# New walks of the step plan, with shifts of single steps for each engine, in a hybrid attention layer

**Trace summary.** How to read it: one execution, slowest core, us unless ns; L and a number is a source line. 1 busy time by engine, 2 the same in 40 slices (tenths; PEclk the granted TensorE clock), 3 DMA queues, 4 the chain that set the end, 5 groups by cost and what they waited for, 6 DMA issues and landing times.

```text
span 376.0 us, 6153 instructions; the slowest of 8 cores (373.2 to 376.0 us)
## 1 busy us (share of the span) xinstructions
PE 366.5 (97%) x2102; PEld 313.7 (83%) x2102; DVE 253.7 (67%) x487; ACT 258.6 (69%) x514; POOL 118.3 (31%) x153
## 2 busy tenths in 40 slices
...
DVE  3532477665666867777695655689657987887874
ACT  4563989945555987567586565688666899676871
...
DMA  6979886500000510611168432129434494423671
GB/s 186 270 248 235 271 260 222 134 28 30 28 31 30 137 58 6 168 58 30 28 189 175 141 109 58 58 63 245 149 103 95 140 256 141 120 71 95 207 197 57
DMA packets 23902, 48.19 MB, mean 128 GB/s; under 512 B 2672, under 2 KB 3264, under 8 KB 23872
## 3 DMA queue, kind: packets, MB, share of 16 engines
...
q0 software_dynamic: 32, 0.01, 0.1%
...
## 4 chain that ended last, share of the span: by engine, by line
PE 79%; DMA 8%; ACT 4%; DVE 3%; issue 2%; SPq 1%; POOL 1%; POOLq 0%; ACTq 0%; DVEq 0%
PE ps L1411 43%; PE ps L1458 8%; PE ps L1429 6%; PE ps L1499 5%; PE ps L1507 5%; PE ps L1523 4%; DMA rawkv<-xT 4%; PE ps L1443 4%; DMA rb<-xn 3%; PE ps L1471 2%; PE ps L1544 1%; DMA rb<-band_bias 1%; ACT wkv L969 1%; PE ps L1478 1%; POOL xs L846 1%
## 5 line engine op out<-in xcount | busy, mean ns | idle before, releaser
L1411 PE MATMUL ps<-wkv,xs 128*128 128x512 f32 (+2 forms) x1002 | 226.3, 365 | 2.2 <-DVE wkv L1163 1.1
L1411 PEld LDWEIGHTS ps<-wkv,xs 128*128 128x128 f32 x1002 | 167.2, 188 | 31.0 <-DVE wkv L1163 1.7
L869 POOL TENSOR_TENSOR kmr<-kms,mhalf 128x4 f32<-128x4 f32 x26 | 27.7, 1064 | 55.8 <-DVE kms L1178 55.8
L1163 DVE TENSOR_TENSOR wqg<-wraw,wqg 128x512 fp32r<-128x512 f32 x49 | 37.7, 771 | 9.1 <-ACT wqg L969 8.4
L1458 PE MATMUL ps<-wqg,xs 128*128 128x512 f32 x144 | 41.8, 401 | 0.0
L1288 DVE TENSOR_TENSOR pt<-ps,pt 128x512 fp32r<-128x512 f32 (+1 forms) x42 | 26.7, 641 | 19.8 <-ACT pt L1107 19.3
L1107 ACT ACTIVATE pt<-ps 128x512 fp32r<-128x512 f32 (+1 forms) x42 | 23.2, 559 | 22.2 <-PE ps L1507 22.1
L1210 DVE SCALAR_TENSOR_TENSOR kst<-ps,cst,kst 64x256 fp32r<-64x256 f32 x52 | 25.1, 483 | 18.4 <-ACT kst L1053 17.5
L1163 DVE TENSOR_TENSOR wkv<-wraw,wkv 128x512 fp32r<-128x512 f32 (+1 forms) x51 | 35.0, 714 | 2.3 <-ACT wkv L969 2.1
L969 ACT ACTIVATE wqg<-wraw 128x512 fp32r<-128x512 f32 x52 | 32.3, 627 | 4.3 <-PE ps L1458 4.0
L907 POOL TENSOR_TENSOR z<-z,rb 128x1024 f32<-128x1024 f32 x8 | 17.1, 2136 | 53.7 <-DVE rb L1282 53.7
...
## 6 DMA issues: line engine op xcount, KB each, us to landing
...
```

The costliest lines, as they stand in the source:

```text
L869: nc.gpsimd.tensor_tensor(kmr[:, i % 4, :], kms[:, :], mhalf[:, 0:HU], ALU.pow).then_inc(s_kmr, 1)
L1163: nc.vector.tensor_tensor(lo, shaped(chunk_raw(c), lo), hi.bitcast(F32), ALU.subtract).then_inc(s_wlo, 1)
L1411: ins = nc.tensor.matmul(ps[:, at, 0:w0], xk, wkv[:, k, w, 0:w0], **flags)
```

**Starting point.**

| | before |
|---|---|
| time, median of 2 runs | 377.84 us |
| the profiled execution's own time | 378.05 us |
| its span on the slowest core (core 2) | 376.0 us |
| spans of the 8 cores | 373.2 to 376.0 us |
| mean granted clock of TensorE, 8 cores | 0.998 to 1.000 |
| TensorE busy on core 2 | 366.5 us |
| bytes moved | 48.19 MB |

**Reference program.**

```python
h = rmsnorm(x, norm_g)
proj = jnp.einsum('bsd,dp->bsp', h, w_in)            # (1024 x 1024) @ (1024 x 6152)
(q_sb, k_sb, v_sb, g_sb, q_ch, k_ch, v_ch, g_ch,
 q_fx, k_fx, v_fx, g_fx, f_logit) = jnp.split(proj, split_points, axis=-1)
o_sb = stick_breaking_attention(split_heads(q_sb), split_heads(k_sb), split_heads(v_sb))
o_ch = chunked_relpos_attention(rmsnorm(split_heads(q_ch), q_norm_ch),
                                rmsnorm(split_heads(k_ch), k_norm_ch),
                                split_heads(v_ch), rel_bias)
log_f = jax.nn.log_sigmoid(f_logit.astype(jnp.float32) + b_forget.astype(jnp.float32))
o_fx = forgetting_attention(rmsnorm(split_heads(q_fx), q_norm_fox),
                            rmsnorm(split_heads(k_fx), k_norm_fox),
                            split_heads(v_fx), log_f.transpose(0, 2, 1))
mixed = jnp.concatenate([merge_heads(o_sb) * jax.nn.silu(g_sb),
                         merge_heads(o_ch) * jax.nn.silu(g_ch),
                         merge_heads(o_fx) * jax.nn.silu(g_fx)], axis=-1)
return x + jnp.einsum('bsm,md->bsd', mixed, w_out)
```

**Change tried.** New values stand in `AT`, `NUDGE` (many more single steps than before) and `SHIFT`. A new table `ENUDGE` shifts one step on one engine alone, and `queue()` adds it. An assertion keeps the steps of one kind in the plan's order on each engine. No operation, buffer or transfer is changed. The diff, with most of the tables left out:

```diff
-AT = {"p0": 1.179, "kv1": -0.085, "kv1b": 0.005, "bl": -0.086, "rw0": 8.464, "xk": 0.868, "x1": 0.141, "x1k": 10.987,
-      "n0": 1.449, "nk": 1.098, "nl": -1.918, "nlk": 2.569, "lead": 1.594, "k1": 0.462, "kvev": 0.286, "knorm": 0.006,
...
+AT = {"p0": 0.956, "kv1": -0.052, "kv1b": 0.005, "bl": 0.707, "rw0": 8.353, "xk": 0.838, "x1": 0.17, "x1k": 12.5,
+      "n0": 1.417, "nk": 1.103, "nl": -1.223, "nlk": 1.631, "lead": 2.107, "k1": 0.44, "kvev": 2.643, "knorm": 0.006,
...
+ENUDGE = {("ACT", "chunk", "kv", 0, 0): -3.519, ("ACT", "chunk", "kv", 0, 1): -3.217,
+          ("ACT", "chunk", "kv", 0, 3): 0.709, ("ACT", "chunk", "kv", 2, 3): 0.055,
...
+          ("SP", "rowload", 5): 0.092, ("SP", "rowload", 6): -0.078, ("SP", "x", 0, 1): -0.157,
+          ("SP", "x", 2, 0): -0.594, ("SP", "x", 3, 0): 0.115, ("SP", "x", 5, 0): -0.368}
...
 def queue(engine):
...
     def place(i):
         t, s = TIMED[i]
         kind = "chunk" if s[0] == "wolo" and engine == "DVE" else s[0]
-        return t + SHIFT.get(f"{engine} {GROUP.get(kind, kind)}", 0.0), i
-
-    return [PLAN[i] for i in sorted(range(len(PLAN)), key=place)]
+        return t + SHIFT.get(f"{engine} {GROUP.get(kind, kind)}", 0.0) + ENUDGE.get((engine,) + s, 0.0), i
+
+    steps = sorted(range(len(PLAN)), key=place)
+    behind = {}
+    for i in steps:
+        kind = "chunk" if PLAN[i][0] == "wolo" and engine == "DVE" else PLAN[i][0]
+        kind = GROUP.get(kind, kind)
+        assert behind.get(kind, -1) < i
+        behind[kind] = i
+    return [PLAN[i] for i in steps]
```

More of the change, by code:

```diff
@@ L85, in width @@
     return P * len(blocks(n // HU))
-AT = {"p0": 1.179, "kv1": -0.085, "kv1b": 0.005, "bl": -0.086, "rw0": 8.464, "xk": 0.868, "x1": 0.141, "x1k": 10.987,
-      "n0": 1.449, "nk": 1.098, "nl": -1.918, "nlk": 2.569, "lead": 1.594, "k1": 0.462, "kvev": 0.286, "knorm": 0.006,
-      "kturn_stick": 4.883, "kturn": 2.968, "qg": 3.135, "qgw": 4.453, "kvw": 3.01, "qev": -5.455, "qturn": 2.564,
-      "first": -2.655, "first_2": 1.407, "span": 1.543, "span_2": 1.364, "span_3": 1.042, "span_4": 0.547,
-      "lag": -1.327, "half": -2.941, "values": 0.479, "recip": -6.181, "weigh": -7.991, "vsplit": -7.216, "gfin": 2.941,
[17 rows of a table removed]
[L112 to L117, removed]
@@ L120 @@
-NUDGE = {("chunk", "kv", 0, 2): -0.864, ("chunk", "kv", 0, 3): -1.04, ("chunk", "kv", 1, 0): -0.362,
[7 rows of a table removed]
[L128 to L154, removed]
@@ L156 @@
-SHIFT = {"SP load": -0.267, "SP bias": -0.282, "SP rowload": 0.314, "POOL wolo": 0.648, "POOL norm": 0.045,
-         "POOL bias": 0.238, "POOL weigh": 0.251, "POOL gather": 0.417, "POOL mixhi": 0.086, "ACT rows": 0.095,
-         "ACT chunk": -0.002, "ACT norm": 0.007, "ACT vev": -0.016, "ACT turn": 0.003, "ACT soft": 0.082,
-         "ACT vsplit": -0.116, "ACT gather": 0.036, "ACT mixhi": 0.241, "DVE chunk": -0.001, "DVE norm": -0.005,
-         "DVE turn": 0.0, "DVE soft": -0.114, "DVE recip": -0.119, "DVE weigh": 0.103, "DVE vsplit": 0.048,
-         "DVE gfin": -0.041, "DVE gather": 0.029, "DVE mixhi": 0.184, "DVE vev": -0.017}
+AT = {"p0": 0.956, "kv1": -0.052, "kv1b": 0.005, "bl": 0.707, "rw0": 8.353, "xk": 0.838, "x1": 0.17, "x1k": 12.5,
+      "n0": 1.417, "nk": 1.103, "nl": -1.223, "nlk": 1.631, "lead": 2.107, "k1": 0.44, "kvev": 2.643, "knorm": 0.006,
+      "kturn_stick": 5.053, "kturn": 2.765, "qg": 5.168, "qgw": 3.65, "kvw": 3.111, "qev": -5.21, "qturn": 2.621,
+      "first": -2.906, "first_2": 1.398, "span": 1.545, "span_2": 1.355, "span_3": 1.042, "span_4": 0.547,
+      "lag": -0.118, "half": -2.23, "values": 0.474, "recip": -5.272, "weigh": -7.223, "vsplit": -5.842,
+      "gfin": 4.694, "gturn": -0.201, "gather": -1.253, "mixhi": -3.955, "first_5": 0.688, "span_5": 0.375,
[17 rows of a table added]
+      "wok": 0.535, "wokk": -2.11, "wog": -6.821, "wogk": -0.467, "wov": -0.329, "wovk": 0.267, "wor": 0.072,
+      "work": 0.28, "wolo_x": -8.577, "wolo_k": -5.731, "wolo_g": -1.398, "wolo_v": -1.765, "wolo_r": 2.303,
+      "wo0": -0.045, "wo": 0.183, "wo_late": 3.904, "wo_last": 3.314, "vals": 0.488, "vstep": 0.24, "vev": 0.095,
+      "first_4": 0.813, "qg_2": 1.072, "kscale": 0.316, "vev_1": 1.181, "softplus": 1.206, "fsum": 0.798,
+      "fturn": 1.357, "qgs": 0.959, "qgs_3": 0.503, "qgs_4": 0.283, "qgs_5": 0.306, "qscale": 0.858, "woe": 0.929,
+      "woek": 0.346, "q0": 0.13, "q0s": 0.125, "q0w": 0.327}
@@ new lines @@
+NUDGE = {("bias", 12): 0.03, ("bias", 15): 0.124, ("bias", 16): -0.174, ("bias", 17): -0.148, ("bias", 18): 0.025,
+         ("bias", 19): 0.312, ("bias", 20): 0.285, ("bias", 21): -0.217, ("bias", 22): 0.003,
[29 rows of a table added]
+         ("chunk", "wo", 8, 1): 0.011, ("chunk", "wo", 9, 0): -0.028, ("chunk", "wo", 9, 1): 0.008, ("decay",): 0.043,
+         ("gather", 10): -0.062, ("gather", 11): 0.171, ("gather", 4): -0.044, ("gather", 5): -0.173,
+         ("gfin", 10): 0.073, ("gfin", 11): -0.22, ("gfin", 3): 0.394, ("gfin", 5): 0.023, ("gfin", 6): -0.029,
+         ("gfin", 9): -0.09, ("gturn", 10): -0.204, ("gturn", 3): 0.022, ("gturn", 9): -0.028, ("knorm", 2, 0): -0.07,
+         ("knorm", 2, 1): 0.03, ("knorm", 2, 3): 0.078, ("knorm", 2, 4): 0.034, ("knorm", 2, 5): 0.03,
+         ("knorm", 2, 6): 0.03, ("knorm", 2, 7): 0.027, ("knorm", 3, 1): -0.499, ("knorm", 3, 2): 0.076,
+         ("knorm", 4, 3): 0.022, ("knorm", 5, 3): -0.028, ("knorm", 5, 4): 0.129, ("knorm", 5, 6): 0.114,
+         ("kscale", 5, 4): 0.134, ("kscale", 5, 7): -0.146, ("kturn", 0, 0): 0.21, ("kturn", 0, 1): 0.339,
+         ("kturn", 0, 2): 0.263, ("kturn", 0, 3): 0.389, ("kturn", 0, 4): 0.177, ("kturn", 0, 5): 0.297,
+         ("kturn", 0, 6): 0.093, ("kturn", 0, 7): 0.059, ("kturn", 1, 0): 0.36, ("kturn", 1, 1): 0.106,
+         ("kturn", 1, 2): 0.292, ("kturn", 1, 4): 0.042, ("kturn", 1, 5): 0.106, ("kturn", 1, 6): -0.064,
+         ("kturn", 1, 7): 0.106, ("kturn", 2, 3): -0.053, ("kturn", 3, 1): 0.033, ("kturn", 3, 5): -0.036,
+         ("kturn", 3, 6): 0.449, ("kturn", 4, 5): -0.096, ("kvev", 0, 0): -0.944, ("kvev", 0, 1): -0.678,
+         ("kvev", 0, 2): -0.291, ("kvev", 0, 3): 0.308, ("kvev", 0, 4): 0.393, ("kvev", 0, 5): 1.571,
+         ("kvev", 0, 6): 1.787, ("kvev", 0, 7): -0.035, ("kvev", 1, 0): -0.02, ("kvev", 1, 1): -0.029,
+         ("kvev", 2, 4): 0.04, ("kvev", 2, 5): 0.179, ("kvev", 2, 6): -0.032, ("kvev", 3, 0): -0.048,
+         ("kvev", 3, 1): -0.291, ("kvev", 3, 7): -0.155, ("kvev", 5, 4): -0.002, ("kvev", 5, 5): 0.069,
+         ("kvev", 5, 7): -0.095, ("load", "kv", 0, 7): -0.391, ("load", "kv", 1, 0): -0.12,
[16 rows of a table added]
+         ("load", "wo", 9, 1): -0.117, ("mixhi", 1): -0.541, ("mixhi", 10): -0.61, ("mixhi", 11): -0.465,
+         ("mixhi", 4): 0.03, ("mixhi", 5): 0.887, ("mixhi", 7): 0.328, ("proj", 0, 0, 0): -5.349,
+         ("proj", 0, 0, 1): -0.444, ("proj", 0, 0, 2): -0.435, ("proj", 0, 0, 4): -0.468, ("proj", 0, 0, 5): 0.044,
+         ("proj", 0, 0, 6): -0.175, ("proj", 0, 0, 7): -0.999, ("proj", 0, 1, 0): -2.353, ("proj", 0, 1, 1): 0.977,
+         ("proj", 0, 1, 2): 0.013, ("proj", 0, 1, 3): 0.044, ("proj", 0, 1, 4): -0.263, ("proj", 0, 1, 5): 0.119,
+         ("proj", 0, 1, 6): 0.158, ("proj", 0, 1, 7): 0.067, ("proj", 0, 2, 0): -2.011, ("proj", 0, 2, 1): 0.569,
+         ("proj", 0, 2, 3): 0.044, ("proj", 0, 2, 4): 0.044, ("proj", 0, 2, 5): 0.398, ("proj", 0, 2, 6): 0.013,
+         ("proj", 0, 2, 7): 0.105, ("proj", 0, 3, 0): -1.78, ("proj", 0, 3, 1): 0.622, ("proj", 0, 3, 2): 0.538,
+         ("proj", 0, 3, 3): 0.535, ("proj", 0, 3, 5): 0.773, ("proj", 0, 3, 6): 0.088, ("proj", 0, 3, 7): 0.376,
+         ("proj", 0, 4, 0): -0.32, ("proj", 0, 4, 1): -0.424, ("proj", 0, 4, 2): 0.044, ("proj", 0, 4, 3): -0.152,
+         ("proj", 0, 4, 6): -0.026, ("proj", 0, 4, 7): 0.666, ("proj", 0, 5, 0): -0.107, ("proj", 0, 5, 1): 0.371,
+         ("proj", 0, 5, 2): 0.044, ("proj", 0, 5, 4): 0.051, ("proj", 0, 5, 5): 0.049, ("proj", 0, 5, 6): 0.054,
+         ("proj", 0, 5, 7): 0.766, ("proj", 0, 6, 0): 1.28, ("proj", 0, 6, 1): 0.292, ("proj", 0, 6, 2): 0.257,
+         ("proj", 0, 6, 3): 0.251, ("proj", 0, 6, 4): 0.048, ("proj", 0, 6, 5): 0.044, ("proj", 0, 6, 6): 0.07,
+         ("proj", 0, 6, 7): 1.091, ("proj", 0, 7, 0): 0.107, ("proj", 0, 7, 1): 0.436, ("proj", 0, 7, 2): 0.352,
+         ("proj", 0, 7, 3): 0.325, ("proj", 0, 7, 4): 0.411, ("proj", 0, 7, 5): 0.314, ("proj", 0, 7, 6): 0.263,
+         ("proj", 0, 7, 7): 0.145, ("proj", 1, 0, 0): 0.067, ("proj", 1, 0, 1): 0.023, ("proj", 1, 0, 4): -0.048,
+         ("proj", 1, 0, 5): 0.059, ("proj", 1, 0, 6): 0.047, ("proj", 1, 0, 7): 0.194, ("proj", 1, 1, 0): 0.08,
+         ("proj", 1, 1, 1): 0.022, ("proj", 1, 1, 2): -0.006, ("proj", 1, 1, 3): -0.056, ("proj", 1, 1, 7): -0.042,
+         ("proj", 1, 2, 2): 0.097, ("proj", 1, 2, 3): 0.037, ("proj", 1, 2, 5): -0.046, ("proj", 1, 2, 6): -0.091,
```

(87 more changed lines are left out.)

50 lines of the change are left out of this document (added), and 105 rows, old and new, of tables (AT, ENUDGE, NUDGE).

**Estimate beforehand.** TensorE was taken to bound the kernel outside its first 80 us and last 10 us. From 377.84 us, about 1.2 us off (end 0.5 to 1, start 0.5, middle plus or minus 1) gave 376.6 us, range 373.8 to 379.4.

**Outcome.** New time over old: 1.0097, so slower.

The changed kernel is slower. The ratio to the kernel before is 1.0097, with a 95% interval of 1.0075 to 1.0119; on the 377.51 us that the kernel before took as the median of ten runs, that is 3.7 us. The profiled execution took 380.48 us, with a span of 378.5 us on its slowest core.

A forecast was written before the change was run, and what follows sets the result against it.

The forecast's parts named there:

- The step on the start: First 80 us: at most 2.2 us of idle can be had; ordering weights against rows of x may bring 0.5 us.
- The step on the end: Last 10 us: better placing GpSimd's two splits among ScalarE's and VectorE's evictions may save about 0.5 to 1 us.
- The step on the middle: Long middle: no gain as TensorE is full, but waits up to 1.1 us may come or go, plus or minus 1 us.
- The slower case: First 40 us: a moved load or row step holds back a buffer of x, 1.1 us repeated, giving 380.5 us.

**Why the prediction was wrong.**

The forecast was 376.6 us, a gain of about 1.2 us, with a range of 373.8 to 379.4 us. The kernel takes about 381 us, 1.0097 times the time before (1.0075 to 1.0119). That it lies within 2% held; the direction did not, nor did the range. The forecast priced what the idle time could give back, 0.5 to 1 us at the end and 0.5 us at the start, and put 1 us either way on waits that come and go. Its sum put nothing on orders that make TensorE stop at those same two places, and there it lost 1.6 and 1.4 us.

**The main cause** is that the new walks make TensorE stop in two places, at the opening and in the last 85 us. Its idle time, in the mean of the cores, grew from 2.6 to 3.4 us ahead of the 25th projection matmul and from 1.7 to 3.3 us from the 851st to the last output matmul. With three things put back to the old order, the kernel took 0.9978 times the time before (0.9962 to 0.9995) instead of 1.0097. Taken off one after the other, the orders of all engines from about 290 us on are worth 0.70% (to 1.0027), the exchange of splits of x and w_kv at the start nothing further (1.0028), and TensorE's order of its first 56 groups of matmuls 0.50% (to 0.9978). Each of the two shares is uncertain by about 0.3%. The remaining 0.22% (0.05 to 0.38%) is a gain of the change.

**The step on the start failed.** It was said that orders of weights against rows of x might bring 0.5 us, as only 2.2 us of idle time could be had. Instead the 25th projection matmul began at 15.41 us, where it had begun at 13.99 us. A bound on what can be won says nothing about what can be lost. TensorE takes its matmuls in the order written and stops at the first whose operand is missing. The old order did seven row blocks of one chunk before the next, so that four matmul groups covered the arrival of the second half of a chunk; the new one asks for this half right away. That order put alone into the kernel before makes it 1.0051 times as long (1.0030 to 1.0072). A second cause can stand beside it: ScalarE and VectorE split a chunk of w_kv ahead of halves of x, and with this exchange alone in the kernel before, ScalarE stood for 2.64 us behind the weights on one core and the kernel took 1.0040 times the time before (1.0022 to 1.0059). In the changed kernel the two do not seem to add: with the exchange undone and the old orders at the end it took 1.0028 times the time before, and 1.0027 with the exchange left in. No run puts TensorE's order back and leaves the exchange, so its share of the loss stays open.

**The step on the end was right in one part and failed in sum.** It expected 0.5 to 1 us from a better place for GpSimd's splits. TensorE's wait of 0.5 us for such a split did vanish. But three waits earlier in that stretch, for splits on VectorE, grew from 0.8, 0.3 and none to 1.7, 0.8 and 0.6 us, and from the 851st projection matmul to the last output matmul the cores took 82.66 us in the mean instead of 81.04 us. With the old orders from about 290 us on it was 81.01 us. The last link of the chain was costed and the waits upstream of it were not.

How the largest of these waits came about can be read on core 1. First TensorE's transposes, before and after: start us, us, engine line, operands, and the wait ahead of them.

```profile
327.84 0.44 PE L1471 MATMUL ps<-ident,rawkv 128*128 128x128 f32 x2 [0.84 <-DVE pt L1288]
```

```profile
328.18 0.44 PE L1684 MATMUL ps<-ident,rawkv 128*128 128x128 f32 x2 [1.72 <-DVE pt L1501]
```

They start 0.34 us later than before, and TensorE stood ready for them 0.54 us earlier (326.46 against 327.00 us). The wait goes with the orders and not with the time of arrival. Over six kernels it is 0.81 to 0.87 us on all eight cores before the change and with the old orders at the end, and 1.72 to 1.76 us on all eight with the new ones, with TensorE arriving anywhere from 326.1 to 331.6 us. What VectorE did ahead of the transposes is read from its lines after the change, then GpSimd's.

```profile
317.93 0.43 DVE L1400 TENSOR_TENSOR rawkv<-rawkv,kmr 128x256 f32<-128x256 f32 x1
...
322.34 0.98 DVE L1423 SCALAR_TENSOR_TENSOR kst<-ps,cst,kst 64x256 fp32r<-64x256 f32 x2 [1.46 <-ACT kst L1266]
323.36 1.56 DVE L1400 TENSOR_TENSOR rawkv<-rawkv,kmr 128x256 f32<-128x256 f32 x1
324.85 1.57 DVE L1508 TENSOR_TENSOR vst<-rawkv,vst 128x320 fp32r<-128x320 f32 x1
...
327.45 0.67 DVE L1501 TENSOR_TENSOR pt<-ps,pt 128x512 fp32r<-128x512 f32 x1
```

```profile
317.96 1.55 POOL L1059 TENSOR_TENSOR xs<-wraw,xs 128x512 fp32r<-128x512 f32 x1
...
323.35 1.29 POOL L1059 TENSOR_TENSOR xs<-wraw,xs 128x512 fp32r<-128x512 f32 x1
324.59 2.95 POOL L1059 TENSOR_TENSOR wqg<-wraw,wqg 128x512 fp32r<-128x512 f32 x2
```

VectorE's product at L1400 takes 1.56 us at 323.36 us, and 0.43 us at 317.93 us. The long one begins 0.01 us behind a split on GpSimd and ends 0.28 us after it (324.92 against 324.64 us). The next, L1508, likewise outlasts the first of the following two splits. TensorE's transposes wait for L1501, at the end of this queue. The Trainium skill, "SBUF — State Buffer", section "Who interferes with whom", says that a VectorE instruction with two inputs in SBUF contends with a GpSimd instruction that reads SBUF, and that the order of issue decides which of the two blocks. The trace agrees: the product of 0.43 us began 0.03 us ahead of a split on GpSimd, and it was that split which took longer, 1.55 us against 1.29 us. In the kernel before the product at this place took 1.18 us, so this is no new effect, only a worse meeting by 0.4 us; no run here moved GpSimd's splits by themselves, so its share of the wait is read, not shown.

**The step on the middle held.** It said that the long middle can't improve, since TensorE is already full there, but that single waits of up to 1.1 us can appear or vanish. From 80 to 280 us TensorE stayed full. Ahead of that, at 61 to 63 us, TensorE had waited 1.07 to 1.34 us on every core for VectorE's split of a chunk of w_kv, and this wait vanished: from the 191st to the 851st projection matmul the cores took 228.28 us in the mean instead of 229.30 us, and TensorE's idle time there fell from 1.14 to 0.07 us. That is the idle time that the forecast had counted from 40 to 80 us, half of the 2.2 us that it said could be had at the start. Against it stands a new wait of 0.4 us for a split of w_qg between 40 and 60 us. The wait was gone on all eight cores of the kernel that measured 0.9978, and it was there on all eight with only TensorE's new opening put into the kernel before. So most of that kernel's 0.22% can be this one wait. Which engine's order removed it stays open.

**The slower case was named with the wrong mechanism.** It had a moved load holding back a buffer of x, up to 380.5 us. Part of the loss did fall in the stretch that it named, but with every transfer of the opening in its changed order, and only TensorE's order and the exchange of splits put back there together with the old end, the kernel was faster than before. The order of transfers is not what costs. The stall of 1.1 us by which this case was priced was not one of the first 40 us either: it stood at 61 to 63 us, and it vanished.

**The slowest core.** The time is that of the slowest core, and its span rose a little more than the mean: the mean of the eight spans rose by 2.9 us (374.18 to 377.05 us; 24 and 8 executions) and the slowest by 3.4 us (375.91 to 379.30 us). The half microsecond between the two is not clear of the scatter, as the slowest core's distance from the mean varies by 0.6 to 0.9 us from one execution to the next (standard deviation). One thing that can make a core slow shows in the profile after. TensorE's first stretches on core 5: us, busy (matmuls), granted clock, DMA share, GB/s.

```profile
0.00:10.00 10.00, 6.44 (x23) 1.00 0.68 177
10.00:20.00 10.00, 9.30 (x33) 0.83 0.96 285
20.00:30.00 10.00, 10.00 (x45) 1.00 0.76 202
```

After 6.44 us of work in 10 us (8.18 us before the change, and a clock of 1.00) part of the next stretch ran at the lower of the two clock levels, 1.2 GHz; the mean there is 0.83. The Trainium skill, "TensorE: Matmul & The Clock Gate", section "What's actually happening", says that the clock follows recent activity and has these two states; the 0.83 against 1.00 agrees. So a stop in the opening may be paid twice, but the busy share of the stretch before does not tell on which core. With the exchange of splits undone in the changed kernel, core 3 was busy for 8.19 us of the first 10 us, stopped for 1.49 and 0.50 us soon after, and had a mean of 0.83 from 10 to 20 us as well; in the kernel before, core 5 stopped for 1.88 us ahead of 12.44 us and kept 1.00.
